# Post norms of a two-block layer stack: multiplying by the norm's row while the norm is being found

### Which function is being tuned?

```python
def rms_norm(x, g):
    xf = x.astype(jnp.float32)
    y = xf * lax.rsqrt(jnp.mean(xf * xf, axis=-1, keepdims=True) + RMS_EPS)
    return (y * g.astype(jnp.float32)).astype(x.dtype)

def first_block(x, ...):
    hn = rms_norm(h, norm_mix_pre[l])
    ...                                             # projections, two mixers, gates: merged
    h = h + rms_norm(merged @ w_out[l], norm_mix_post[l])      # post norm 1
    f = conv_ffn(rms_norm(h, norm_ffn_pre[l]), ffn_w_up[l], ffn_conv_w[l], ffn_conv_b[l], ffn_w_down[l])
    h = h + rms_norm(f, norm_ffn_post[l])                      # post norm 2

def second_block(x, ...):
    h = h + 0.5 * swiglu(rmsnorm(h, ffn1_norm[i]), ...)
    ...                                             # mixers, a second feed-forward, a gate
    return rmsnorm(h, final_norm)
```

### What was edited?

In ScalarE's program, the square of a quarter of the projection (of which only the sum is used) no longer writes its unused result to `xn` but to a tile that is done with. In VectorE's program, each quarter is multiplied by the norm's row into `xn` as soon as its square is done; the sum of the two squares' sums is taken ahead of the second of these products; and behind the reciprocal root one scalar_tensor_tensor for each quarter multiplies `xn` by the root and adds the residual.

```diff
@@ ScalarE, out_squares
                 for c in range(2):
                     out_part(act, n, m, c)
-                    act.activation(xn[:, m, c * 512:(c + 1) * 512], pb[4 + 2 * m + c][:, :], ACT.Square,
+                    done = merged[:, 4 * m + 2 * c:4 * m + 2 * c + 2, :] if n == 1 else (cgate, cval)[m][:, c, :, :]
+                    act.activation(done.rearrange("p i n -> p (i n)"), pb[4 + 2 * m + c][:, :], ACT.Square,
                                    scale=1.0 / 32, accum_out=norm_s[:, 8 + 2 * m + c:9 + 2 * m + c]
                                    ).then_inc(S("post_sq"), 1)
@@ VectorE, out_normed
                 def out(m):
-                    dve.wait_ge(S("post_sq"), 4 * n + 2 * m + 2)
-                    dve.scalar_tensor_tensor(out=norm_s[:, 22 + m:23 + m], in0=norm_s[:, 8 + 2 * m:9 + 2 * m],
-                                             scalar=RMS_EPS, in1=norm_s[:, 9 + 2 * m:10 + 2 * m], op0=ALU.add,
-                                             op1=ALU.add).then_inc(S("post_ms"), 1)
-                    dve.wait_ge(S("post_rt"), 2 * n + m + 1)
                     dve.wait_ge(S(row_sem), landed)
                     for c in range(2):
                         cc = slice(c * 512, (c + 1) * 512)
-                        ins = dve.scalar_tensor_tensor(out=xn[:, m, cc], in0=pb[4 + 2 * m + c][:, :],
-                                                       scalar=norm_s[:, 24 + m:25 + m], in1=row[:, cc],
-                                                       op0=ALU.mult, op1=ALU.mult)
+                        dve.wait_ge(S("post_sq"), 4 * n + 2 * m + c + 1)
+                        if c:
+                            dve.scalar_tensor_tensor(out=norm_s[:, 22 + m:23 + m], in0=norm_s[:, 8 + 2 * m:9 + 2 * m],
+                                                     scalar=RMS_EPS, in1=norm_s[:, 9 + 2 * m:10 + 2 * m], op0=ALU.add,
+                                                     op1=ALU.add).then_inc(S("post_ms"), 1)
+                        ins = dve.tensor_tensor(xn[:, m, cc], pb[4 + 2 * m + c][:, :], row[:, cc], ALU.mult)
                     link(ins)
+                    dve.wait_ge(S("post_rt"), 2 * n + m + 1)
                     for c in range(2):
                         cc = slice(c * 512, (c + 1) * 512)
-                        dve.tensor_tensor(resid[:, m, cc], resid[:, m, cc], xn[:, m, cc],
-                                          ALU.add).then_inc(S("resid_done"), 1)
+                        dve.scalar_tensor_tensor(out=resid[:, m, cc], in0=xn[:, m, cc], scalar=norm_s[:, 24 + m:25 + m],
+                                                 in1=resid[:, m, cc], op0=ALU.mult,
+                                                 op1=ALU.add).then_inc(S("resid_done"), 1)
```

### What did one profiled run look like?

One profiled execution on the slowest core, in us unless ns is written; L12 is line 12 of the kernel. 1 busy time (PEld: TensorE's weight loads), 2 busy tenths in 40 slices (PEclk: granted clock), 3 DMA queues, 4 the chain that ended last, 5 costly groups with the idle time before them and its releaser, 6 DMA issues.

```text
span 1152.8 us, 20369 instructions
## 1 busy us (share of the span) xinstructions
PE 1087.1 (94%) x8602; PEld 989.5 (86%) x8602; DVE 686.1 (60%) x789; ACT 542.1 (47%) x577; POOL 165.9 (14%) x148
## 2 busy tenths in 40 slices
PE   5999899999979999998999998999999899999986
PEld 5978787989879999878999986889887799998875
DVE  6757555767667778445445434478876645454354
ACT  5484133534456666336554333535743554444352
POOL 1000371000002211001212301050000112221000
PEclk8999999999989999998999999899999999999989
DMA  8534123526455555544655555545433556555540
GB/s 264 184 114 158 60 76 111 180 91 215 146 164 184 182 182 183 185 155 148 186 184 186 188 189 180 186 133 169 158 110 110 176 172 187 183 187 188 193 146 36
DMA packets 125295, 185.29 MB, mean 161 GB/s; under 512 B 3184, under 2 KB 96672, under 8 KB 125232
## 3 DMA queue, kind: packets, MB, share of 16 engines
q1 hardware_dynamic: 123264, 177.73, 46.7%
q0 software_dynamic: 1968, 6.65, 1.7%
HBM read 183.31 MB, written 1.05 MB: 160 GB/s over the span
## 4 chain that ended last, share of the span: by engine, by line
PE 83%; DVE 10%; ACT 3%; issue 2%; POOL 1%; DMA 1%; SPq 0%; DVEq 0%; POOLq 0%; ACTq 0%
PE bank L571 42%; PE bank L597 28%; PE bank L647 4%; DVE w_lo L1492 3%; PE bank L780 2%; ACT w_hi L1139 1%; DVE xbc_f L2031 1%; DVE x_lo L1536 1%; PE bank L1101 1%; DMA w_raw<-in_w_in 1%; ACT xn L1175 1%; POOL norm_s L466 1%; PE bank L697 0%; PE bank L999 0%; PE bank L1121 0%
## 5 line engine op out<-in xcount | busy, mean ns | idle before, releaser
L1492 DVE TENSOR_TENSOR w_lo<-w_raw,w_hi 128x2048 fp32r<-128x2048 f32 x167 | 395.5, 2375 | 270.9 <-ACT w_hi L1139 270.7
L571 PE MATMUL bank<-x_hi,w_hi 128*128 128x256 f32 x1392 | 397.4, 286 | 9.6 <-DVE x_lo L1536 8.4
L571 PE MATMUL bank<-x_lo,w_hi 128*128 128x256 f32 x1392 | 396.1, 285 | 0.0
L571 PE MATMUL bank<-x_hi,w_lo 128*128 128x256 f32 x1392 | 395.3, 284 | 0.0
L1139 ACT ACTIVATE w_hi<-w_raw 128x2048 fp32r<-128x2048 f32 x167 | 318.5, 1917 | 141.3 <-DMA w_raw<-in_ffn_w_down 87.7
L571 PEld LDWEIGHTS bank<-x_hi,w_hi 128*128 128x128 f32 x1392 | 267.1, 192 | 11.7 <-issue 6.6
L571 PEld LDWEIGHTS bank<-x_hi,w_lo 128*128 128x128 f32 x1392 | 266.8, 192 | 0.0
L571 PEld LDWEIGHTS bank<-x_lo,w_hi 128*128 128x128 f32 x1392 | 266.1, 191 | 0.0
L597 PE MATMUL bank<-w_hi,x_hi 128*128 128x512 f32 x224 | 94.1, 420 | 4.3 <-DVE x_lo L1536 4.3
L597 PE MATMUL bank<-w_lo,x_hi 128*128 128x512 f32 x224 | 91.4, 408 | 0.0
L597 PE MATMUL bank<-w_hi,x_lo 128*128 128x512 f32 x224 | 90.8, 405 | 0.0
(11 more groups left out here) (414 smaller groups left out, 1326.6 us busy)
## 6 DMA issues: line engine op xcount, KB each, us to landing
w_raw<-in_w_in SPq DMA_DIRECT2D x45, 1024.0 KB, 5.1
w_raw<-in_ffn_w_up SPq DMA_DIRECT2D x44, 1024.0 KB, 5.1
w_raw<-in_ffn_w_down SPq DMA_DIRECT2D x33, 1024.0 KB, 4.9
w_raw<-in_ffn_w_gate SPq DMA_DIRECT2D x22, 1024.0 KB, 5.1
w_raw<-in_w_out SPq DMA_DIRECT2D x12, 1024.0 KB, 4.9
w_raw<-in_w_branch_ret SPq DMA_DIRECT2D x4, 1024.0 KB, 5.0
w_raw<-in_ple_w_gate SPq DMA_DIRECT2D x4, 1024.0 KB, 5.0
w_raw<-in_w_branch_rw SPq DMA_DIRECT2D x2, 1024.0 KB, 5.1
```

The lines of the kernel that those rows point to most:

```text
L571: mm = pe.matmul(dst, w[:, w_slot, c0:c0 + P], x, start=(first and n == 0), stop=(last and n == 2))
L1492: dve.tensor_tensor(w_lo[:, u % RING, :], w_raw[:, u % RING, :], w_hi[:, u % RING, :], ALU.subtract).then_inc(lo_split, 1)
```

### What were the times without the change?

| | before |
|---|---|
| time, median of 3 runs | 1155.16 us (1152.48 to 1158.38) |
| profiled execution: its time, its span | 1154.74 us, 1152.8 us |
| TensorE matmuls busy | 1087.1 us (94%) |
| VectorE busy | 686.1 us (60%) |
| ScalarE busy | 542.1 us (47%) |
| GpSimd busy | 165.9 us (14%) |
| mean granted TensorE clock | 0.971 |

### What was expected?

It took TensorE to be starved at the post norms by a chain through ScalarE, VectorE and GpSimd. Gains of 1.4 - 0.1 + 0.4 = 1.7 us per stage, 3.4 us in all, gave 1151.8 us, between 1147.5 and 1155.5.

### What happened to the run time?

Run time stayed within half a per cent, down by 0.21%.

| | before | after |
|---|---|---|
| time, median of 17 runs each | 1157.44 us (1152.48 to 1159.20) | 1154.93 us (1152.98 to 1156.06) |
| ratio, 95% interval | | 0.9979 (0.9971 to 0.9987) |
| profiled execution: its time, its span | 1154.74 us, 1152.8 us | 1156.06 us, 1154.1 us |
| its mean granted TensorE clock | 0.971 | 0.971 |

The change makes the kernel faster by 2.5 us, or 0.21% (0.13% to 0.29%, so 1.5 to 3.4 us). The kernel before has, over its 17 runs, a median 2.3 us above that of the first three of them. The two profiled executions happen to lie the other way round (one of the fastest of before, the slowest of after), so only stretches of the two traces may be compared, not their spans.

A forecast was written before the change was run, and what follows sets the result against it.

The forecast's parts named there:

- The chain: Post norm, root to residual's square: 2.17 us become 0.78; with product delay and earlier sum, 1.4 - 0.1 + 0.4 = 1.7 us.
- The halves' gains do not add up: At each post norm, the first half's gain only frees VectorE earlier; the second half's sum then comes 0.4 us earlier.
- The next stage is bound by TensorE and should keep the gain: Behind each post norm, the next stage should keep the gain, 1.7 us per stage, 3.4 us in all.
- strongest way to the other side: After each earlier TensorE restart the clock returns 4 us later, costing 2 us of work per stage and leaving 1157 us.
- a clock that stays at full speed: Behind post norms, sparing TensorE's low-clock restart would take some 4 us more per stage, to 1144 us; thought unlikely.
- Within 0.5%: Whole kernel's time changes by no more than 0.5%: chance 0.78, against 0.18 for faster and 0.04 for slower.

### Why was the prediction half right?

**What made the kernel faster.** Two products of each half of the rows with the norm's row and its scale, 1.41 us for the pair, stood on VectorE between the reciprocal root and the residual. Now they run while the norm is found. The chain from the second quarter's square to the next product became 1.82 us shorter at post norm 1 (16.67 to 14.85 us) and 1.75 us at post norm 2 (15.06 to 13.31 us), 3.6 us in all. The time fell by 2.5 us (1.5 to 3.4 us). In the one profiled execution of each kernel 1.2 us of the 3.6 us were given back in the stage behind post norm 1, where 6.18 us of work ran at TensorE's low clock instead of 3.43 us. How much is given back in the mean of many executions is not shown.

**The chain: right.** The prediction took 1.4 us off behind the root, added 0.1 us because the second product with the row outlasts GpSimd's root, and expected the second half's sum 0.4 us earlier, 1.7 us per norm. From the second half's sum to the square of its new residual 1.29 us went (2.98 to 1.69 us), and the sum came 0.41 us closer to the last quarter's square (1.13 to 0.72 us). The new product takes 683 ns and the scalar operation 748 ns, against 0.69 and 0.75 us assumed. The Trainium skill, VectorE: DVE Perf Modes, in the section "The TRN2 errata", gives a formula for a float32 tensor_tensor add that makes 691 ns of 512 elements; the trace's 683 ns for a multiplication, with one operand in PSUM, lie close to it.

**"The halves' gains do not add up": right that they do not, but too simply put.** The prediction had the first half's gain do no more than free VectorE earlier. With the new order for the first half alone the chain from the second quarter's square to the next product fell by 0.6 and 0.5 us at the two norms, with that for the second half alone by 0.3 and 0.7 us, and with both by 1.8 us each. Together they are worth more than the sum. With the second half alone changed, its first new product runs ahead of the sum on a VectorE that is not yet free, and the sum starts 1.72 us behind the last square's start instead of 1.13 us; the first half's gain makes the room in which that product costs nothing.

**"The next stage is bound by TensorE and should keep the gain": the step that failed.** The prediction put the loss behind the norm at nothing. TensorE does bound that stage, but its speed behind a restart is not fixed. In six kernels (before, after, either half alone, and the first two with 16 extra products in TensorE's gap at each post norm), from none to 6.18 us of the stage's work ran at half clock, and half of that time is lost: without that loss the stage lasts 180.6 to 181.0 us in all twelve stretches behind the two norms. In the profiled executions of before and after, TensorE's restart behind post norm 1 came 1.8 us earlier and the clock's rise 0.9 us later, both counted from the second quarter's square, so 2.75 us more of work ran at half speed and the stage took 1.2 us longer (183.74 against 182.52 us). At post norm 2 nothing was lost (182.67 and 182.69 us). The prediction had this as its strongest way to the other side, with 2 us lost at both norms; it came true in part, at one of the two.

That the shorter gap caused this later rise is not shown. Further on, in code that the change does not touch, the same two executions differ as much: the same 146 products took 29.87 us at a mean clock of 0.89 after the change and 28.22 us at 0.94 before it. One execution of each kernel cannot tell such chance from an effect of the change. The price that the prediction set on a clock that stays at full speed, some 4 us per stage, was too high: in the one stage where it stayed, the kernel before took 1.7 us less (180.98 against 182.69 us).

Executions of one kernel lose different amounts: of 34 of the kernel before, the 13 with a mean granted clock of 0.968 took 1158.8 us on average and the 12 at 0.971 took 1155.8 us. The Trainium skill, TensorE: Matmul & The Clock Gate, in the section "What's actually happening", says that the instants at which the gate can switch are not set by the kernel's start, so that the same kernel loses different amounts in different runs. The runs agree.

How much the clock takes on average is only an estimate. The mean clock of 34 runs of the kernel before and of 17 after is 0.9697 and 0.9702. As the low clock is half of full speed, twice what is missing to 1, times mean spans of 1155.2 and 1152.7 us, makes about 70.0 and 68.6 us at half speed per execution, 1.4 us less. If the 3.6 us of idle time that went were at the low clock, some 2.2 us more of work fall into it, which costs 1.1 us and would make 2.5 us of 3.6. The uncertainty of that 1.4 us, about 1 us, is nearly as large as the figure itself.

**The time itself.** The forecast of 1151.8 us took 3.4 us from 1155.16 us, the median of three runs. Over 17 runs the kernel before has 1157.44 us, and the change ends at 1154.93 us: of the 3.1 us by which the forecast was off, 2.3 us are the base and 0.9 us the gain, 2.5 instead of 3.4 us. The forecast gain lies at the upper end of the measured 1.5 to 3.4 us, so the times alone hardly tell the two apart. "Within 0.5%" was the likeliest class and the outcome; the range of 1147.5 to 1155.5 us held it, near its upper end.

**What stays open.** Whether the clock takes this share of 1.1 us in the mean over many executions, and whether the shorter gap has any part in when it rises. Filling TensorE's gap between its transposes of the two halves with 16 extra products did not settle it, as the clock fell behind them too, in three of four gaps.

### What carries over to other kernels?

When a chain between two matrix products waits for a scalar, look for the factors in the operation behind it that do not need the scalar, and apply them while it is being found; price the gain by what then stands between the scalar and the next engine, and place the early operation so that nothing the scalar itself needs has to wait for it. Where two such chains follow each other on one engine, judge the change on both together: here either half alone gave 0.3 to 0.7 us per norm and the two together 1.8 us. A shorter idle gap of TensorE is worth its length only if the clock comes back as early, and a median of three runs, with a spread of 6 us, is no base for a gain of 3 us.

### What did the runs show of the hardware?

- With 16 products of 512 columns (3.89 us) in a gap of TensorE, the granted clock still fell at three of four gaps, twice only after the next stage's work had begun at full speed, 1.46 and 0.45 us into it. The one where it held had the same filling.
- Work at the low clock costs half its time with little else to it: the same length of stage takes 180.98 us without any and 183.74 us with 6.18 us of it.
- Executions of one kernel differ along with the clock: of 34 of the kernel before, the 13 with a mean granted clock of 0.968 took 3.0 us longer on average than the 12 at 0.971.
- A scalar_tensor_tensor of 128x512 float32 out of PSUM took 746 ns (median) with its scalar read from a tile, and 688 ns where the scalar is a constant of the instruction.
